# Attention with one division per head output: ones beside the values sum the exponentials

## The chip, the cores and the metric

The kernel runs on one core of a Trainium2 chip. Its time is the device time of one execution in microseconds (us); lower is better. TensorE (PE) multiplies matrices into PSUM, VectorE (DVE), ScalarE (ACT) and GpSimd (POOL) work on tiles, and SyncE (SP) issues most loads. The engines run their own instruction streams in order and wait for each other on semaphores.

## The reference

Two layers of a trunk serve 128 prompt tokens and 512 sample tokens. Each layer has a token-mixing part with four branches, an output projection, and a convolutional feed-forward part. The change lies in the attention branch alone: eight heads, queries and keys of 64 + 32 columns (content and rotary part), values of 64 columns. The 512 sample queries see 640 keys (their own 512 and 128 cached ones), the 128 prompt queries see their own 128 keys.

```
q = (rmsnorm(q_a) @ w_q_b) * SOFTMAX_SCALE
kn, vv = kv_expand(c_kv, w_kv_b)
s = einsum('bqhd,bkhd->bhqk', qn, k_nope) + s_pe
p = softmax(s, axis=-1)
out = einsum('bhqk,bkhd->bqhd', p, v)
branch_a = out.reshape(B, L, MLA_W) @ w_o_mla
```

Everything is float32; the outputs are both groups' tokens and the new compressed keys.

## The kernel before

Tokens lie along the free axis, 644 columns in all: 128 prompt columns, 512 sample columns and padding (REGIONS names the two stretches). Weights of the large products are split by GpSimd into a high and a low part, and TensorE makes three matmuls for each of their tiles.

PSUM is used as four sets of two banks. In the attention stage sets 0 and 1 take scores and the projections of the next pair, set 2 the transposed probabilities, set 3 a head's output. The order of the work is written out by hand, engine by engine; the uses of each set are counted, and `set_full` and `set_empty` hand it to and fro.

Heads are handled in four pairs a layer, three of them in a loop and the last one written out. A pair has ten items, five for each head: four blocks of 128 sample queries with 640 keys, and one block of 128 prompt queries with 128 keys. An item passes through the engines in this way:

- TensorE computes scores into set 0 or 1 (`scores`, L680), two items ahead.
- VectorE takes the negated maximum of each row out of PSUM (`max_item`, L1520).
- ScalarE takes the exponential with that maximum as bias, writes it to `probs` and sums each row into `exp_sum` (`exp_item`, L1010), and frees the set of scores.
- VectorE divides: a reciprocal of the sum, then a product over the row (`normalise_item`, L1525), and signals `probs_ready`.
- TensorE transposes the probabilities block by block into set 2 (`transposes`, L698), and ScalarE copies them to `probs_t` (`copy_item`, L1018).

After the five items of a head, `weighted` (L705) multiplies the values with `probs_t`: five matmuls with 512 moving columns for the sample queries and one with 128 for the prompt queries, the stationary operand being the head's 64 columns of `v_pair`. The result stands in partitions 0 to 63 of set 3; `head_out` (L1532) copies it to the rows of `br` that belong to the head, frees set 3 and counts `attn_ready`. In `pair` the first head's `weighted` stands behind the transposes of item 5, and its `head_out` on VectorE behind item 6, ahead of the maximum of item 8.

In the second half of a pair TensorE also makes the next pair's queries, keys and values (`expand_q`, `expand_k`, `expand_v`), which take sets 0 and 1 as soon as items 8 and 9 have left them; ScalarE copies them out, and VectorE rotates the queries (`expand`, L1506) ahead of the second head's `head_out`. VectorE fills each item of the first three pairs with one tap of a depthwise convolution (`tap`, L1542), and the last pair with a layer norm. GpSimd works meanwhile on the other half of that convolution or splits weights. At the end of the stage ScalarE waits on `attn_ready` (L1077) before it splits `br` for the merge.

Of the kernel before, what the change touches and what calls it, by code (L numbers as in the profile page):

```python
# [55 lines left out]
TOK = SAMPLE0 + DEC_SEQ + 2  # L56
HALF = TOK // 2
REGIONS = ((0, SEQ, 0), (SAMPLE0, DEC_SEQ, 1))
NBLK = 5
BLOCK_COL = [0] + [SAMPLE0 + P * b for b in range(4)]  # L60
KEYS = DEC_SEQ + PAST
NKEY = KEYS + SEQ
# [39 lines left out]
N_PAIRS = HEADS // 2  # L102
# [44 lines left out]
def trunk_kernel(nc, x_in, cond_in, w_ada, w_lin, w_merge, w_pair, params_in, tables_in, ctx_ckv, ctx_kpe, const_in,  # L147
                 y_out, ckv_out, kpe_out):
    with ExitStack() as ctx:
# [30 lines left out]
        mod_g = sb("mod_g", 2 * DC, shape=[DC, 2])  # L180
        small = sb("small", 96)
        var_e, rstd, nw_a, nw_b = (small[:, 8 * i:8 * i + NBLK] for i in range(4))
        neg_max, exp_sum, inv_sum = (small[:, 32 + 2 * i:34 + 2 * i] for i in range(3))
        bn = small[:, 48:48 + 6 * NBLK].rearrange("p (b n) -> p b n", b=NBLK)
        mean_var = small[:, 80:80 + 2 * NBLK].rearrange("p (b n) -> p b n", b=NBLK)
        u0 = end[0]
# [2 lines left out]
        def u(name, start, words, dt=F32, shape=None):  # L189
            assert start % 8 == 0 and start + words <= U_WORDS, (name, start + words, U_WORDS)  # L190
            return sb(name, words, dt, u0 + 4 * start, shape)


        yb = u("yb", 0, DC * TOK, shape=[DC, TOK])

        qa = u("qa", 0, QC * TOK, shape=[QC, TOK])
        ckv = u("ckv", 1936, KVC * NKEY, shape=[KVC, NKEY])
        v_pair = u("v_pair", 3472, NKEY, shape=[6, P])
        q_raw = u("q_raw", 4240, 2 * TOK, shape=[2, TOK])
        q_rot = u("q_rot", 5528, 2 * DEC_SEQ, shape=[2, DEC_SEQ])  # L200
        k_t = u("k_t", 6552, 2 * NKEY, shape=[2, NKEY])
        probs = u("probs", 8088, 2 * KEYS, shape=[2, KEYS])
        probs_t = u("probs_t", 9368, 5 * DEC_SEQ, shape=[5, DEC_SEQ])
        probs_tp = u("probs_tp", 11928, SEQ)
# [9 lines left out]

        br_hi = u("br_hi", 0, 10 * TOK, F32R, shape=[10, TOK])
        br_lo = u("br_lo", 10 * TOK, 10 * TOK, F32R, shape=[10, TOK])
        A_END = 20 * TOK

        br = u("br", A_END, 10 * TOK, shape=[10, TOK])
        conv_x = u("conv_x", A_END + 6440, 2 * 688, shape=[2, 688])  # L220
        conv_tok = u("conv_tok", A_END + 6440, NBLK * 256, shape=[NBLK, 256])
# [3 lines left out]

        mg_hi = u("mg_hi", A_END, DC * TOK, F32R, shape=[DC, TOK])
        mg_lo = u("mg_lo", A_END + DC * TOK, DC * TOK, F32R, shape=[DC, TOK])
        E0 = A_END + 2 * DC * TOK
        sq = u("sq", E0, 2 * TOK, shape=[2, TOK])
        sq_sum = u("sq_sum", E0 + 2 * TOK, TOK)  # L230
        inv_rms = u("inv_rms", E0 + 2 * TOK, TOK)
# [3 lines left out]
        hx = u("hx", E0 + 1936, 2 * TOK, shape=[2, TOK])  # L235
# [26 lines left out]
        def line(s, n, lo=0, hi=P):  # L262

            return pset(s).rearrange("p a b -> p (a b)")[lo:hi, 0:n]

        def region(s, g, lo=0, hi=P):

            return ps[lo:hi, 2 * s + g, 0:(SEQ, DEC_SEQ)[g]]
# [4 lines left out]
        def sem(name):  # L273
            return ctx.enter_context(nc.semaphore(name))
# [49 lines left out]
        v_ready = sem("v_ready")  # L324
        max_ready = sem("max_ready")
        exp_ready = sem("exp_ready")
        probs_ready = sem("probs_ready")
        pt_ready = sem("pt_ready")
        attn_ready = sem("attn_ready")
        br_part = sem("br_part")  # L330
# [18 lines left out]
        def set_use(L, phase, s, k):  # L349

            return L * SET_LAYER[s] + (SET_PRE[s] + SET0[phase][s] + k)
# [123 lines left out]
        def _(pe):  # L475
# [112 lines left out]
            with pe.Fori(0, DEPTH) as L:  # L588
# [108 lines left out]

                def transposes(p, i, use):  # L698
                    pe.wait_ge(set_empty[2], use(2, i) + 1)
                    pe.wait_ge(probs_ready, (L * N_PAIRS + p) * 10 + (i + 1))  # L700
                    for b in range(5 if i % 5 < 4 else 1):
                        last = pe.transpose(ps[:, 4 + b // 4, (b % 4) * P:(b % 4 + 1) * P], probs[:, i % 2, b * P:(b + 1) * P], ident)  # L702
                    last.then_inc(set_full[2], 1)

                def weighted(p, hd, use):  # L705

                    pe.wait_ge(set_empty[3], use(3, hd) + 1)
                    pe.wait_ge(pt_ready, (L * N_PAIRS + p) * 10 + 5 * (hd + 1))
                    if hd == 0:
                        pe.wait_ge(v_ready, L * N_PAIRS + p + 1)  # L710
                    vs = slice(hd * V_HEAD, (hd + 1) * V_HEAD)
                    for b in range(5):
                        pe.matmul(ps[0:V_HEAD, 7, :], v_pair[:, b, vs], probs_t[:, b, :], start=(b == 0), stop=(b == 4))  # L713
                    pe.matmul(ps[0:V_HEAD, 6, 0:SEQ], v_pair[:, 5, vs], probs_tp[:, :], start=True, stop=True).then_inc(set_full[3], 1)

                def pair(p, use, expand_next, between=None):
                    scores(p, 0, use)
# [141 lines left out]
        def _(ac):  # L859
# [64 lines left out]
            with ac.Fori(0, DEPTH) as L:  # L924
# [74 lines left out]
                def expanded_kv(p, use, k):  # L999

                    n = L * N_PAIRS + p
                    ac.wait_ge(set_full[0], use(0, k) + 1)
                    ac.activation(k_t[0:QK_NOPE, 0, :], line(0, NKEY, 0, QK_NOPE), ACT.Copy).then_inc(k_ready, 1)
                    ac.wait_ge(set_full[1], use(1, k) + 1)
                    ac.activation(v_pair[:, :, :].rearrange("p a b -> p (a b)"), line(1, NKEY), ACT.Copy).then_inc(v_ready, 1)
                    ac.wait_ge(v_ready, n + 1)
                    ac.sem_inc(set_empty[1], 1)
                    ac.sem_inc(pw_used, 1)

                def exp_item(p, i, use):  # L1010
                    n, s, keys = (L * N_PAIRS + p) * 10 + (i + 1), i % 2, KEYS if i % 5 < 4 else SEQ
                    ac.wait_ge(max_ready, n)
                    ac.activation(probs[:, s, 0:keys], line(s, keys), ACT.Exp, bias=neg_max[:, s:s + 1],
                                  accum_out=exp_sum[:, s:s + 1]).then_inc(exp_ready, 1)
                    ac.wait_ge(exp_ready, n)
                    ac.sem_inc(set_empty[s], 1)

# [195 lines left out]
        def _(dv):  # L1213
# [166 lines left out]
            with dv.Fori(0, DEPTH) as L:  # L1380
# [125 lines left out]
                def expand(p, use, k):  # L1506
                    n = L * N_PAIRS + p
                    for hd in range(2):
                        dv.wait_ge(q_part, n * 2 + (hd + 1))
                        sample = slice(SAMPLE0, SAMPLE0 + DEC_SEQ)  # L1510
                        rotate(q_rot[64:96, hd, :], q_raw[64:96, hd, sample], q_raw[96:P, hd, sample])
                        dv.drain()
                        dv.sem_inc(q_ready, 1)
                    dv.wait_ge(set_full[0], use(0, k + 1) + 1)
                    dv.tensor_copy(k_t[0:QK_NOPE, 1, :], line(0, NKEY, 64, P)).then_inc(k2_ready, 1)
                    dv.wait_ge(k2_ready, n + 1)
                    dv.wait_ge(k_ready, n + 1)
                    dv.sem_inc(set_empty[0], 1)
# [3 lines left out]
                    dv.wait_ge(set_full[s], use(s, i // 2) + 1)  # L1522
                    dv.tensor_reduce(neg_max[:, s:s + 1], line(s, keys), AX.X, ALU.max, negate=True).then_inc(max_ready, 1)

                def normalise_item(p, i):  # L1525
                    s, keys = i % 2, KEYS if i % 5 < 4 else SEQ
                    dv.wait_ge(exp_ready, (L * N_PAIRS + p) * 10 + (i + 1))
                    dv.reciprocal(inv_sum[:, s:s + 1], exp_sum[:, s:s + 1])
                    dv.drain()  # L1529
                    dv.tensor_scalar(probs[:, s, 0:keys], probs[:, s, 0:keys], inv_sum[:, s:s + 1], None, ALU.mult).then_inc(probs_ready, 1)  # L1530

                def head_out(p, hd, use):  # L1532
                    dv.wait_ge(set_full[3], use(3, hd) + 1)
                    rows = slice(64 * hd, 64 * hd + 64)
                    for c0, m, g in REGIONS:
                        dst = br[rows, p, c0:c0 + m] if isinstance(p, int) else br[rows, bass.ds(p, 1), c0:c0 + m].rearrange("p a b -> p (a b)")
                        dv.tensor_copy(dst, region(3, g, 0, V_HEAD))
                    dv.drain()
                    dv.sem_inc(set_empty[3], 1)
                    dv.sem_inc(attn_ready, 1)  # L1540

                def tap(k):  # L1542

                    dv.scalar_tensor_tensor(out=conv_acc[:, 1, 0:CLEN], in0=conv_x[:, 1, bass.ds(k, CLEN)],
                                            scalar=par[:, bass.ds(k + tap1, 1)], in1=conv_acc[:, 1, 0:CLEN], op0=ALU.mult, op1=ALU.add)

                def pair(p, use, expand_next, between=None):
                    max_item(p, 0, use)
                    for i in range(10):
                        if i + 1 < 10:  # L1550
                            max_item(p, i + 1, use)
                        normalise_item(p, i)
                        if expand_next:
                            tap(p * 10 + (i + 1))
                        if between is not None:
                            between(i)
                        if i == 6:
                            head_out(p, 0, use)
                    if expand_next:
                        expand(p + 1, use, 5)  # L1560
                    head_out(p, 1, use)

                expand(0, lambda s, k: set_use(L, "expand", s, k), 0)
                with dv.Fori(0, N_PAIRS - 1) as p:
                    pair(p, lambda s, k: set_use(L, "pair", s, k) + p * PAIR_USES[s], True)
# [305 lines left out]
```

## Time and profile before

| | before |
|---|---|
| median of three runs | 2735.32 us (2733.73 to 2735.55) |
| the profiled execution | 2733.34 us |
| its span, first to last instruction | 2731.5 us |
| TensorE busy | 2473.2 us (91%) |
| VectorE busy | 1636.3 us (60%) |
| ScalarE busy | 536.3 us (20%) |
| GpSimd busy | 1303.7 us (48%) |
| mean granted TensorE clock | 0.936 |
| attention stages | 233.5 to 413.0 us and 1566.1 to 1747.5 us |

Busy time is the time in which an engine had an instruction of its own running, as a share of the span. An engine can be busy and wait for nobody, or be idle at no cost; what sets the time is read from the waits of the stage at hand. The granted clock is given as a share of TensorE's full clock: 1.00 is 2.4 GHz and 0.50 is 1.2 GHz.

### The profile page before, as it was taken

Reading aid. Unit: us, or ns where it says so; the run is one execution under the profiler, and the core shown is the slowest. Engines: PE = TensorE matmul, PEld = TensorE weight load, DVE = VectorE, ACT = ScalarE, POOL = GpSimd, SP = SyncE. Lnnn points to the kernel's source line nnn. Section 1 sums busy time; section 2 is a strip of 40 time slices with the busy share of each in tenths; the row PEclk is TensorE's granted clock in tenths of the full one; section 3 lists DMA queues with packets and bytes.
Section 4 is the critical chain, followed back from the end, with each engine's and each line's share of the span. In section 5 each row is a group of like instructions: output and inputs, shape, how many; then the busy total and the mean of one; then the engine's idle time right before and its main releaser. Section 6 shows DMA issues by size and latency. Waiting matters only on the chain.

```text
span 2731.5 us, 44570 instructions
## 1 busy us (share of the span) xinstructions
PE 2473.2 (91%) x15092; PEld 2303.1 (84%) x15092; DVE 1636.3 (60%) x2288; ACT 536.3 (20%) x917; POOL 1303.7 (48%) x1232
## 2 busy tenths in 40 slices
PE   7897889999978999999969888899999789999996
PEld 7894449999977998899969745699999688889995
DVE  4558756444347777765473786644451677776655
ACT  1203432110022111112221144311011211111221
POOL 1458304555534544465525761165555244445552
PEclk9998989999978999999969989999999799999998
DMA  5110103333312333222212101133332133332221
GB/s 209 57 53 13 40 8 103 117 117 97 95 43 74 104 106 102 81 72 73 66 30 85 34 10 38 39 121 117 94 114 79 28 105 104 104 103 68 72 70 58
DMA packets 100479, 211.92 MB, mean 78 GB/s; under 512 B 10208, under 2 KB 17824, under 8 KB 100384
## 3 DMA queue, kind: packets, MB, share of 16 engines
q1 hardware_dynamic: 84832, 151.66, 18.9%
q10 hardware_dynamic: 15552, 59.02, 6.0%
q8 instruction: 57, 0.93, 0.1%
q14 instruction: 38, 0.31, 0.0%
HBM read 207.71 MB, written 2.93 MB: 77 GB/s over the span
## 4 chain that ended last, share of the span: by engine, by line
PE 68%; DVE 12%; DVEq 11%; ACT 3%; issue 3%; DMA 1%; ACTq 1%; SPq 0%
PE ps L495 37%; PE ps L838 10%; PE ps L515 6%; DVEq L1263 4%; DVE ada_part L1260 4%; PE ps L713 3%; PE ps L565 3%; DVEq L1668 2%; PE ps L528 2%; PE ps L659 1%; DVEq L1674 1%; DVEq L1529 1%; PE ps L689 1%; PE ps L702 1%; PE ps L579 1%
## 5 line engine op out<-in xcount | busy, mean ns | idle before, releaser
L435 POOL TENSOR_SCALAR w_hi<-w_raw 128x512 fp32r<-128x512 f32 x552 | 371.8, 674 | 1222.0 <-PE ps L495 296.4
L437 POOL TENSOR_TENSOR w_lo<-w_raw,w_hi 128x512 fp32r<-128x512 f32 x552 | 758.7, 1374 | 81.4 <-issue 1.2
L495 PE MATMUL ps<-h_hi,w_hi 128*128 128x322 f32 x2688 | 636.5, 319 | 0.0
L495 PE MATMUL ps<-h_lo,w_hi 128*128 128x322 f32 x2688 | 631.9, 317 | 0.0
L495 PE MATMUL ps<-h_hi,w_lo 128*128 128x322 f32 x2688 | 627.8, 315 | 0.0
L495 PEld LDWEIGHTS ps<-h_lo,w_hi 128*128 128x128 f32 x2688 | 466.9, 194 | 0.0
L495 PEld LDWEIGHTS ps<-h_hi,w_hi 128*128 128x128 f32 x2688 | 465.2, 194 | 1.3 <-issue 1.3
L495 PEld LDWEIGHTS ps<-h_hi,w_lo 128*128 128x128 f32 x2688 | 466.1, 194 | 0.0
L1260 DVE SCALAR_TENSOR_TENSOR ada_part<-ada_raw,cond,ada_part 128x384 f32<-128x384 f32 x448 | 341.5, 803 | 19.3 <-issue 3.4
L1688 DVE TENSOR_TENSOR a_lo<-act,a_hi 128x644 fp32r<-128x644 f32 x88 | 135.3, 1541 | 148.6 <-ACT a_hi L1175 147.6
L1671 DVE SCALAR_TENSOR_TENSOR up_y<-up_x,par,up_y 128x644 f32<-128x644 f32 x176 | 179.3, 1060 | 13.2 <-issue 11.3
L838 PE MATMUL ps<-a_hi,w_hi 128*128 128x322 f32 x704 | 162.8, 313 | 6.7 <-DVE a_lo L1688 6.7
L838 PE MATMUL ps<-a_hi,w_lo 128*128 128x322 f32 x704 | 163.1, 313 | 0.0
L838 PE MATMUL ps<-a_lo,w_hi 128*128 128x322 f32 x704 | 162.8, 312 | 0.0
L1617 DVE SCALAR_TENSOR_TENSOR mtmp<-gate_t,ps 128x644 f32<-128x644 f32 x48 | 39.4, 821 | 173.0 <-ACT gate_t L1106 114.7
L1666 DVE TENSOR_SCALAR up_y<-up_x,par 128x644 f32<-128x644 f32 x88 | 65.1, 782 | 123.1 <-ACT up_x L1157 123.1
L838 PEld LDWEIGHTS ps<-a_hi,w_hi 128*128 128x128 f32 x704 | 119.6, 191 | 8.0 <-DVE a_lo L1688 7.8
L838 PEld LDWEIGHTS ps<-a_hi,w_lo 128*128 128x128 f32 x704 | 119.6, 191 | 0.0
L838 PEld LDWEIGHTS ps<-a_lo,w_hi 128*128 128x128 f32 x704 | 119.5, 191 | 0.0
L1106 ACT ACTIVATE gate_t<-ps,half_gate 128x644 f32<-128x644 f32 x64 | 51.3, 801 | 340.6 <-PE ps L495 337.2
L1223 DVE TENSOR_TENSOR sq_sum<-sq_sum,sq 128x644 f32<-128x644 f32 x38 | 39.3, 1035 | 128.5 <-ACT sq L867 127.0
L1164 ACT ACTIVATE up_t<-up_y 128x644 f32<-128x644 f32 x44 | 32.7, 744 | 414.3 <-DVE up_y L1671 414.3
(200 smaller groups left out, 3492.4 us busy)
## 6 DMA issues: line engine op xcount, KB each, us to landing
w_raw<-in_w_lin_dram SPq DMA_DIRECT2D x360, 256.0 KB, 2.6
ada_raw<-in_w_ada_dram ACTq DMA_DIRECT2D x32, 1536.0 KB, 6.7
w_raw<-in_w_merge_dram SPq DMA_DIRECT2D x144, 256.0 KB, 2.7
ada_pre<-in_w_ada_dram ACTq DMA_DIRECT2D x4, 2048.0 KB, 21.8
w_raw<-in_w_merge_dram SPq DMA_DIRECT2D x48, 128.0 KB, 2.0
pw<-in_w_pair_dram SPq DMA_DIRECT2D x8, 640.0 KB, 3.9
x<-in_x_dram SPq DMA_DIRECT2D x8, 322.0 KB, 6.0
out_y_dram<-x SPq DMA_DIRECT2D x8, 322.0 KB, 2.3
```

Of the source, the lines that this page charges most:

```text
L435: pool.tensor_scalar(w_hi[:, s, 0:n * P], raw, 1.0, 0.0, ALU.mult, ALU.add)
L437: pool.tensor_tensor(w_lo[:, s, 0:n * P], raw, w_hi[:, s, 0:n * P], ALU.subtract).then_inc(w_split[s], 1)
L495: last = pe.matmul(ps[:, 2 * s + j, 0:HALF], w, a[:, j * HALF:(j + 1) * HALF], start=(k == 0 and i == 0), stop=(k == total - 1 and i == 2))
L515: last = pe.matmul(ps[:, 2 * s + j, 0:HALF], w, a[:, j * HALF:(j + 1) * HALF], start=(k == 0 and i == 0), stop=(k == DC - 1 and i == 2))
L565: last = pe.matmul(ps[:, 6, b:b + 1], sq[:, c % 2, BLOCK_COL[b]:BLOCK_COL[b] + P], ones[:, 0:1], start=False, stop=(c == DC - 1 and b == N ...
L713: pe.matmul(ps[0:V_HEAD, 7, :], v_pair[:, b, vs], probs_t[:, b, :], start=(b == 0), stop=(b == 4))
L838: last = pe.matmul(ps[:, 2 * s + j, 0:HALF], w, a[:, j * HALF:(j + 1) * HALF], start=(start and i == 0), stop=(stop and i == 2))
L1260: last = dv.scalar_tensor_tensor(out=acc[:, g, 0:n, :], in0=w, scalar=cond[:, k, g:g + 1], in1=acc[:, g, 0:n, :], op0=ALU.mult, op1=ALU.add)
L1263: dv.drain()
L1666: dv.tensor_scalar(up_y[:, j, :], up_x[:, j, 2:2 + TOK], col("ffn_dw", v, 1), col("ffn_dw_b", v), ALU.mult, ALU.add)
L1671: last = dv.scalar_tensor_tensor(out=up_y[:, j, :], in0=up_x[:, j, 1 + tap:1 + tap + TOK], scalar=col("ffn_dw", v, tap), in1=up_y[:, j, :] ...
L1688: dv.tensor_tensor(a_lo[:, n % 2, :], src, a_hi[:, n % 2, :], ALU.subtract).then_inc(a_ready, 1)
```

## The change

The exponentials go to TensorE as they are. ScalarE no longer sums them, and VectorE no longer divides them; `transposes` waits for `exp_ready`, and `probs_ready` is gone. `v_pair` grows from 128 to 192 columns a block of keys, 64 of the first head, 64 of ones, 64 of the second head, and moves to another place in SBUF; VectorE writes the ones once a layer, and ScalarE's copy of the values leaves them out. `weighted` uses 128 stationary columns: the values and the ones for the first head, the ones and the values for the second. Set 3 then holds a head's output in 64 partitions and, in each of the other 64, the sum of the exponentials. `head_out` takes the reciprocal of these sums over both stretches of columns, drains, and multiplies the output by it on the way to `br`. In the first three pairs a drain stands ahead of each convolution tap.

```
                 def transposes(p, i, use):
-                    pe.wait_ge(probs_ready, (L * N_PAIRS + p) * 10 + (i + 1))
+                    pe.wait_ge(exp_ready, (L * N_PAIRS + p) * 10 + (i + 1))
...
+                    def values_and_ones(b):
+                        return v_pair[:, b, hd:hd + 2, :].rearrange("p a b -> p (a b)")
                     for b in range(5):
-                        pe.matmul(ps[0:V_HEAD, 7, :], v_pair[:, b, vs], probs_t[:, b, :], start=(b == 0), stop=(b == 4))
-                    pe.matmul(ps[0:V_HEAD, 6, 0:SEQ], v_pair[:, 5, vs], probs_tp[:, :], start=True, stop=True)
+                        pe.matmul(ps[:, 7, :], values_and_ones(b), probs_t[:, b, :], start=(b == 0), stop=(b == 4))
+                    pe.matmul(ps[:, 6, 0:SEQ], values_and_ones(5), probs_tp[:, :], start=True, stop=True)
...
-                    ac.activation(v_pair[:, :, :].rearrange("p a b -> p (a b)"), line(1, NKEY), ACT.Copy)
+                    ac.activation(v_pair[:, :, 0:3:2, :], line(1, NKEY).rearrange("p (b h c) -> p b h c", b=6, h=2), ACT.Copy)
...
-                    ac.activation(probs[:, s, 0:keys], line(s, keys), ACT.Exp, bias=neg_max[:, s:s + 1],
-                                  accum_out=exp_sum[:, s:s + 1]).then_inc(exp_ready, 1)
+                    ac.activation(probs[:, s, 0:keys], line(s, keys), ACT.Exp, bias=neg_max[:, s:s + 1]).then_inc(exp_ready, 1)
...
-                def normalise_item(p, i):
-                    dv.wait_ge(exp_ready, (L * N_PAIRS + p) * 10 + (i + 1))
-                    dv.reciprocal(inv_sum[:, s:s + 1], exp_sum[:, s:s + 1])
-                    dv.drain()
-                    dv.tensor_scalar(probs[:, s, 0:keys], probs[:, s, 0:keys], inv_sum[:, s:s + 1], None, ALU.mult).then_inc(probs_ready, 1)
...
                 def head_out(p, hd, use):
                     dv.wait_ge(set_full[3], use(3, hd) + 1)
+                    for c0, m, g in REGIONS:
+                        dv.reciprocal(hx[rows, hd, c0:c0 + m], region(3, g, other, other + 64))
+                    dv.drain()
                     for c0, m, g in REGIONS:
-                        dv.tensor_copy(dst, region(3, g, 0, V_HEAD))
+                        dv.tensor_tensor(dst, region(3, g, lo, lo + 64), hx[rows, hd, c0:c0 + m], ALU.mult)
...
-                        normalise_item(p, i)
                         if expand_next:
+                            dv.drain()
                             tap(p * 10 + (i + 1))
...
+                dv.memset(v_pair[:, :, 1, :], 1.0)
+                dv.drain()
                 expand(0, lambda s, k: set_use(L, "expand", s, k), 0)
```

## Rows read from the trace of the kernel before

**Rows 1.** The page's first line.

```profile
span 2731.5 us, 44570 instructions
```

**Rows 2.** Windows of first halves of middle pairs: stretch, length, busy (instructions), PEclk, DMA.

```profile
284.70:301.12 16.42, 12.59 (x57) 7.51 (x57) 14.43 (x27) 10.98 (x21) 4.36 (x4) 1.00 0.12 40
327.05:347.61 20.56, 16.61 (x59) 10.73 (x58) 17.02 (x26) 10.97 (x21) 9.08 (x8) 0.75 0.40 128
...
sum 75.71, PE 57.69 PEld 36.05 DVE 64.51 ACT 43.82 POOL 27.91; mean PE 14.42 PEld 9.01 DVE 16.13 ACT 10.96 POOL 6.98
```

**Rows 3.** VectorE's timeline in the second pair: start, length, instruction.

```profile
290.60 0.81 DVE L1523 TENSOR_REDUCE small<-ps 128x1 f32<-128x640 f32 x1
291.34 0.15 DVE L1528 RECIPROCAL small<-small 128x1 f32<-128x1 f32 x1
291.57 0.55 DVE L1530 TENSOR_SCALAR probs<-probs,small 128x640 f32<-128x640 f32 x1
...
292.85 0.82 DVE L1523 TENSOR_REDUCE small<-ps 128x1 f32<-128x640 f32 x1
```

**Rows 4.** ScalarE's timeline in the third pair; in brackets the idle time before.

```profile
353.19 0.80 ACT L1013 ACTIVATE probs<-ps,small 128x640 f32<-128x640 f32 x1 [0.18 <-ACT probs_t L1028]
353.88 0.19 ACT L1013 ACTIVATION_READ_ACCUMULATOR probs<-ps,small 128x1 f32 x1
354.31 0.70 ACT L1028 ACTIVATE probs_t<-ps 128x640 f32<-128x640 f32 x1 [0.23 <-PE ps L702]
```

**Rows 5.** TensorE's timeline in the third and fourth pair.

```profile
339.68 1.91 PE L689 MATMUL ps<-k_t,q_rot 96*128 96x512 f32 x2
...
342.88 1.91 PE L689 MATMUL ps<-k_t,q_rot 96*128 96x512 f32 x2
...
347.54 4.50 PE L713 MATMUL ps<-probs_t,v_pair 128*64 128x512 f32 x10
...
406.43 6.17 PE L713 MATMUL ps<-probs_t,v_pair 128*64 128x512 f32 x10 [0.46 <-ACT probs_tp L1031]
```

**Rows 6.** Window of one microsecond in that later weighted sum.

```profile
407.00:408.00 1.00, 1.00 (x3) 0.23 (x2) 0.00 (x0) 0.00 (x0) 0.00 (x0) 0.50 0.00 0
```

**Rows 7.** Single lines of the kernel: ns min/median/max, first and last start.

```profile
L713 PE MATMUL ps<-probs_t,v_pair x160: 592/592/1116, 257.2 to 1746.6; 128*64 128x512 f32 x160
L1528 DVE RECIPROCAL small<-small x80: 147/154/166, 239.0 to 1738.2; 128x1 f32<-128x1 f32 x80
```

**Rows 8.** Groups by line and shape: busy us, mean ns of one, idle before.

```profile
L659 PE MATMUL ps<-qa,pw 128*128 128x512 f32 x96 | 43.8, 592 | 0.0
L1537 DVE COPY br<-ps 64x512 f32 x12 | 8.1, 674 | 0.0
L1487 DVE TENSOR_TENSOR hx<-ps,tables 128x512 f32<-128x512 f32 x4 | 2.7, 679 | 0.0
L1460 DVE MEMSET br<- 128x2 f32 x8 | 0.5, 60 | 0.0
```

**Rows 9.** Timeline of the second pair's second half.

```profile
305.94 0.88 DVE L1537 COPY br<-ps 64x128 f32 x2 [2.58 <-PE ps L714]
...
309.69 0.49 PE L659 MATMUL ps<-qa,pw 128*128 128x128 f32 x2 [0.15 <-ACTq L1016]
```

**Rows 10.** Timeline at the first two changes of pair.

```profile
284.34 0.88 DVE L1537 COPY br<-ps 64x128 f32 x2 [0.44 <-DVE k_t L1515]
287.47 0.80 ACT L1013 ACTIVATE probs<-ps,small 128x640 f32<-128x640 f32 x1
...
324.50 0.88 DVE L1537 COPY br<-ps 64x128 f32 x2 [2.21 <-PE ps L714]
...
329.94 0.80 ACT L1013 ACTIVATE probs<-ps,small 128x640 f32<-128x640 f32 x1
```

**Rows 11.** Timeline of the last pair's second half.

```profile
398.89 0.88 DVE L1537 COPY br<-ps 64x128 f32<-64x128 f32 x2 [3.68 <-PE ps L714]
...
402.01 0.80 ACT L1013 ACTIVATE probs<-ps,small 128x640 f32<-128x640 f32 x1 [0.47 <-DVE small L1523]
```

More of the change, by code:

```diff
@@ L182, in trunk_kernel @@
         var_e, rstd, nw_a, nw_b = (small[:, 8 * i:8 * i + NBLK] for i in range(4))
-        neg_max, exp_sum, inv_sum = (small[:, 32 + 2 * i:34 + 2 * i] for i in range(3))
+        neg_max = small[:, 32:34]
         bn = small[:, 48:48 + 6 * NBLK].rearrange("p (b n) -> p b n", b=NBLK)
@@ L194, in trunk_kernel @@
         yb = u("yb", 0, DC * TOK, shape=[DC, TOK])
+        A_END = 20 * TOK
+        E0 = A_END + 2 * DC * TOK
         qa = u("qa", 0, QC * TOK, shape=[QC, TOK])
         ckv = u("ckv", 1936, KVC * NKEY, shape=[KVC, NKEY])
-        v_pair = u("v_pair", 3472, NKEY, shape=[6, P])
+        v_pair = u("v_pair", E0 + 5792, 6 * 3 * V_HEAD, shape=[6, 3, V_HEAD])
         q_raw = u("q_raw", 4240, 2 * TOK, shape=[2, TOK])
@@ L216, in trunk_kernel @@
         br_lo = u("br_lo", 10 * TOK, 10 * TOK, F32R, shape=[10, TOK])
-        A_END = 20 * TOK
         br = u("br", A_END, 10 * TOK, shape=[10, TOK])
@@ L227, in trunk_kernel @@
         mg_lo = u("mg_lo", A_END + DC * TOK, DC * TOK, F32R, shape=[DC, TOK])
-        E0 = A_END + 2 * DC * TOK
         sq = u("sq", E0, 2 * TOK, shape=[2, TOK])
@@ L326, in trunk_kernel @@
         exp_ready = sem("exp_ready")
-        probs_ready = sem("probs_ready")
         pt_ready = sem("pt_ready")
@@ L710, in weighted @@
                         pe.wait_ge(v_ready, L * N_PAIRS + p + 1)
-                    vs = slice(hd * V_HEAD, (hd + 1) * V_HEAD)
+                    def values_and_ones(b):
+                        return v_pair[:, b, hd:hd + 2, :].rearrange("p a b -> p (a b)")
                     for b in range(5):
-                        pe.matmul(ps[0:V_HEAD, 7, :], v_pair[:, b, vs], probs_t[:, b, :], start=(b == 0), stop=(b == 4))
-                    pe.matmul(ps[0:V_HEAD, 6, 0:SEQ], v_pair[:, 5, vs], probs_tp[:, :], start=True, stop=True).then_inc(set_full[3], 1)
+                        pe.matmul(ps[:, 7, :], values_and_ones(b), probs_t[:, b, :], start=(b == 0), stop=(b == 4))
+                    pe.matmul(ps[:, 6, 0:SEQ], values_and_ones(5), probs_tp[:, :], start=True, stop=True).then_inc(set_full[3], 1)
                 def pair(p, use, expand_next, between=None):
@@ L1004, in expanded_kv @@
                     ac.wait_ge(set_full[1], use(1, k) + 1)
-                    ac.activation(v_pair[:, :, :].rearrange("p a b -> p (a b)"), line(1, NKEY), ACT.Copy).then_inc(v_ready, 1)
+                    ac.activation(v_pair[:, :, 0:3:2, :], line(1, NKEY).rearrange("p (b h c) -> p b h c", b=6, h=2), ACT.Copy).then_inc(v_ready, 1)
                     ac.wait_ge(v_ready, n + 1)
@@ L1523, in max_item @@
                     dv.tensor_reduce(neg_max[:, s:s + 1], line(s, keys), AX.X, ALU.max, negate=True).then_inc(max_ready, 1)
-                def normalise_item(p, i):
-                    s, keys = i % 2, KEYS if i % 5 < 4 else SEQ
-                    dv.wait_ge(exp_ready, (L * N_PAIRS + p) * 10 + (i + 1))
-                    dv.reciprocal(inv_sum[:, s:s + 1], exp_sum[:, s:s + 1])
-                    dv.drain()
-                    dv.tensor_scalar(probs[:, s, 0:keys], probs[:, s, 0:keys], inv_sum[:, s:s + 1], None, ALU.mult).then_inc(probs_ready, 1)
                 def head_out(p, hd, use):
                     dv.wait_ge(set_full[3], use(3, hd) + 1)
-                    rows = slice(64 * hd, 64 * hd + 64)
+                    lo, other = 64 * hd, 64 * (1 - hd)
+                    rows = slice(lo, lo + 64)
+                    for c0, m, g in REGIONS:
+                        dv.reciprocal(hx[rows, hd, c0:c0 + m], region(3, g, other, other + 64))
+                    dv.drain()
                     for c0, m, g in REGIONS:
                         dst = br[rows, p, c0:c0 + m] if isinstance(p, int) else br[rows, bass.ds(p, 1), c0:c0 + m].rearrange("p a b -> p (a b)")
-                        dv.tensor_copy(dst, region(3, g, 0, V_HEAD))
+                        dv.tensor_tensor(dst, region(3, g, lo, lo + 64), hx[rows, hd, c0:c0 + m], ALU.mult)
                     dv.drain()
```

## The prediction

> **What bounds the kernel now.** The page comes first: a span of 2731.5 us [rows 1], beside the execution's own 2733.3 us, 2.0 us under the median of the runs, 2735.3. The sum below is made against 2733.3. The page's slices show the two attention stages as the stretches where TensorE (PE) loses its even rate; the change touches nothing else, so I read only these, pair by pair. A pair has a first half (from its first scores to the first weighted sum) and a second half, where the next pair's projections fill TensorE.
>
> The windows of the four middle pairs' first halves: they take 75.7 us in all, and even in the one where TensorE's granted clock stays at 1.00 it is busy only 12.6 of 16.4 us while VectorE (DVE) is busy 14.4 [rows 2]. VectorE's timeline says why: maximum, reciprocal, division of the probabilities and one convolution tap follow each other without a gap, 2.25 us from one maximum to the next [rows 3]. ScalarE (ACT) needs less: exponential 0.80, the read of its accumulator 0.19, copy 0.70, with 0.18 between them [rows 4]. TensorE needs 3.2 us for an item at half clock [rows 5]: where it has stood idle the granted clock reads 0.50, the 1.2 GHz level [rows 6], and then TensorE itself is the limit. So VectorE ends the waits at full clock, TensorE at half clock.
>
> **Part by part.** *Removed from each of 80 items:* one reciprocal (0.15) and one scaling (0.55) on VectorE, which TensorE's transposes waited for, and ScalarE's accumulator read (0.19). From start to start the two VectorE steps hold 0.23 and 0.47 us, so an item falls there from 2.25 to 1.55 us, 1.65 with the drain that now stands before the tap [rows 3]. ScalarE is next: 0.80 + 0.18 + 0.70 + 0.18 = 1.86 us [rows 4]. For the full-clock pair that gives: first exponential over at 288.3 [rows 10], the second at 289.15, three full items and the short one later 296.1, transposes by 296.9; the weighted sum starts at about 297 where it was at 301.1. Its first half falls from 16.4 to 12.3 us. Where a pair begins at half clock two items cost 3.2 instead of 1.86: 12.3 + 2.7 = 15.0, taken as 15.5 because GpSimd's weight splitting meets some taps. Four times that is 62 against 75.7 [rows 2]: -13.7 us. In the first pair of a layer GpSimd's convolution holds up the taps, and in the last the layer norm sits on VectorE, so I take back only the 0.70 us of four items each: -2.8 in four halves, -11.2. First halves together: -25 us.
>
> *The matmuls of the weighted sum* now fill 128 stationary columns, not 64. A 512-column matmul with 128 stationary columns has a mean of 592 ns [rows 8], which is also the median of the present one with 64 [rows 7], and the ones are part of the same instructions: nothing. *The scattered copy of the values* reads and writes as many elements: nothing, and up to 1 us a pair would be under the pair change's table load. *The memset of the ones,* 384 columns ahead of the first rotation, and a drain: at most a copy's rate, 0.5 us, twice: +1.
>
> *Added to each of 16 head outputs:* two reciprocals over 128 and 512 columns out of PSUM, a drain, and two products in place of two copies. The products cost what the copies cost (679 against 674 ns for 512 columns [rows 8]; both copies together 0.88 us [rows 9]). The reciprocals are the open price, because the kernel has only a reciprocal of one column, 147 to 166 ns [rows 7]. Below: a one-input pass over 640 columns takes 0.55 us, so at most 0.86 ns a column [rows 3], and as dear as the copy it replaces it would be 0.88 us for both. Above: of its median of 154 ns [rows 7] at most 94 can belong to the column, since the shortest instruction of the engine takes 60 [rows 8]; 640 columns would then be 60 us. No row leans to either end: a column of 1 ns or of 8 ns both hide in the spread of 147 to 166. A price known only between 0.86 and 94 is taken near the middle of that scale, the root of the product, 9.0; I take 8 ns. Then the two cost 1.2 + 4.25 = 5.4 us, and a head output 5.4 + 0.1 + 0.9 = 6.4 us instead of 0.88.
>
> The Trainium skill (VectorE: DVE Perf Modes, the section Walkthrough: the 8-slice pipeline in each mode) says that Reciprocal is an iterative divide with a repeat count of 8. If that means eight passes over a column, an estimate by the Trainium skill with the copy's 1 ns for a pass is 8 ns a column and the sum is the one below; if the eight are spread over the slices, a column costs one pass and the first rival holds. No run here shows which.
>
> What waits for a head output: on VectorE the next maximum is queued behind it. *Second half:* the head output starts at 305.94; behind it come the maximum of item 8, its exponential, and the next query projection at 309.69, which needs that item's PSUM set [rows 9]. Now 305.94 + 6.4 + 0.2 + 0.82 + 0.1 + 0.8 + 0.1 = 314.4 (output, gap, maximum, gap, exponential, gap), and +4.6 us in six pairs, +27.6. TensorE then stands for some five us, and comes back cold: ten weighted matmuls after such a wait took 6.17 us against 4.50 [rows 5], so +1.7 six times, +10.2. *Pair change:* the head output starts at 324.50, the next pair's first exponential at 329.94 [rows 10], held by its table load; now 324.5 + 6.4 + 0.15 + 0.82 + 0.1 = 332.0, +2.0. In the first pair 284.34 and 287.47 [rows 10] give in the same way +4.3. Mean 3.15, six times: +18.9. *Last pair:* head output at 398.89, item 8's exponential at 402.01 [rows 11], then 406.4, +4.4; the steps after it are 0.8 shorter without divisions, so the second weighted sum starts +3.6 later, on a clock colder by about 1 us, and the last head output, which the merge's first splits wait for, is 5.5 longer: +10.1, twice, +20.2.
>
> Sum: -25 + 27.6 + 10.2 + 18.9 + 20.2 + 1 = +53; 2733.3 + 53 = 2786 us.
>
> **The rivals.** *A reciprocal column costs one pass.* Both reciprocals 0.88 us, a head output 1.9 us. Item 8's maximum then comes at 305.94 + 2.1 and its exponential when ScalarE is ready anyway; the pair change has 5.4 us of room for 1.9; in the last pair one us saved on items meets one us more in the output. What is left is the first halves, with TensorE hardly cooled: 4 x 13.2 = 53 against 75.7, and -11.2, and +1: -33, 2701 us. For it: nothing in the row of one column speaks against it. Against it: only that the row allows a hundred times as much. It decides below about 3.7 ns a column (2.7 us for the pair of reciprocals), where six second halves at +1.9, six pair changes at +0.4, two last pairs at +3.5 and some cold restarts make up the gain.
>
> *A price near that point:* 3 to 4.5 ns a column, and the time lies between 2720 and 2745.
>
> *The first halves give nothing back,* because TensorE, stopped twice a pair, runs them at half clock: six items at its 3.2 us [rows 5] and the start are the 20 us of today's slower ones. With 8 ns a column that is 2786 + 25 = 2811 us. For it speaks a half that already reads 0.75 [rows 2]; against it, that the clock came back within one weighted sum [rows 5].
>
> **How the numbers follow.** The case summed here 0.60, the half-clock one 0.10, the price near the balance 0.07, the cheap column 0.23. The likeliest gives 2786 us, its own range with 7 to 9.5 ns and cold restarts of 1 to 3 us is 2760 to 2815. Signs are split 7 to 3, so the range must reach into the cheap case: 2700 to 2825 leaves out about half of that case and the far end of the half-clock one, under 2 in 10. From 0.2% (5.5 us, about what a measurement of this kernel tells from no change): faster 0.26 (the cheap column and part of the balance), same 0.04, slower 0.70.
>
> **What would show it.** The groups of the reciprocals at the head output: 512 columns at about 4.2 us mean my price, at 0.7 the rival. The item period on VectorE in the middle pairs should be set by ScalarE at 1.9 us at full clock. The query projection behind the first head output should start some 8.4 us after the head output began, not 3.75, with TensorE idle before it and a granted clock of 0.50 behind. The weighted matmuls should keep 592 ns. What makes the prediction wrong is above all the reciprocal's price; next, TensorE's clock in the first halves.

## The result, and the profile after

The changed kernel takes 2777.28 us (median of four runs, 2776.06 to 2780.39) against 2734.53 us for the kernel before in the same measurement: a ratio of 1.0159, 95% interval 1.0142 to 1.0177. It is slower, as forecast, by less than forecast (2786 us). The profiled execution took 2776.71 us, 43.4 us more than the profiled one before (2733.34).

The page's first line, and under it VectorE's groups of the new head output by line and shape (busy us, mean ns of one | idle before):

```profile
span 2774.9 us, 44284 instructions
...
L1528 DVE RECIPROCAL hx<-ps 64x512 f32<-64x512 f32 x16 | 52.6, 3290 | 0.0
L1528 DVE RECIPROCAL hx<-ps 64x128 f32<-64x128 f32 x16 | 15.3, 955 | 54.1 <-PE ps L713 53.4 <-DVE k_t L1513 0.6
L1532 DVE TENSOR_TENSOR br<-ps,hx 64x512 f32 x12 | 8.2, 680 | 0.0
L1532 DVE TENSOR_TENSOR br<-ps,hx 64x128 f32 x12 | 3.5, 288 | 2.2 <-issue 2.2
```

The open price can be read here. From 128 to 512 columns the reciprocal grows by 3290 - 955 = 2335 ns, 6.08 ns a column; the product on the same shapes grows by 392 ns, 1.02 a column. Both reciprocals run in 4.16 us, and a head output, from its first reciprocal to the end of its products, takes some 5.25 us where it took 0.88 [rows 9].

The same windows as in [rows 2], first scores to first weighted sum of the four middle pairs:

```profile
282.92:303.99 21.07, 14.14 (x56) 8.98 (x57) 15.61 (x18) 10.32 (x14) 4.77 (x4) 0.84 0.09 31
334.71:354.19 19.48, 15.07 (x58) 9.76 (x57) 14.27 (x17) 10.33 (x14) 8.83 (x8) 0.82 0.42 135
...
sum 81.07, PE 58.45 PEld 37.50 DVE 59.51 ACT 41.30 POOL 27.10; mean PE 14.61 PEld 9.37 DVE 14.88 ACT 10.32 POOL 6.77
```

They are longer, not shorter: 81.07 against 75.71 us, and the one that ran at a granted clock of 1.00 now reads 0.84. Yet at full clock the items themselves did become shorter. VectorE's timeline late in the first of these windows, where [rows 3] showed 2.25 us from one maximum to the next, and ScalarE's beside it:

```profile
299.93 0.82 DVE L1521 TENSOR_REDUCE small<-ps 128x1 f32<-128x640 f32 x1 [0.59 <-PE ps L689]
300.98 0.90 DVE L1539 SCALAR_TENSOR_TENSOR conv_acc<-conv_x,par,conv_acc 128x655 f32<-128x655 f32 x1 [0.23 <-issue]
301.80 0.82 DVE L1521 TENSOR_REDUCE small<-ps 128x1 f32<-128x640 f32 x1
```

```profile
300.48 0.70 ACT L1026 ACTIVATE probs_t<-ps 128x640 f32<-128x640 f32 x1 [0.58 <-PE ps L700]
301.37 0.79 ACT L1012 ACTIVATE probs<-ps,small 128x640 f32<-128x640 f32 x1 [0.19 <-ACT probs_t L1026]
```

One maximum follows the other after 1.87 us. The exponential starts right behind ScalarE's own copy, 0.62 us after its maximum was ready; VectorE has no slack either, since between the two maxima it is idle only for the 0.23 us of the drain. What is lost stands ahead of the items, at the change of pair (timeline, first change of the first layer):

```profile
282.85 4.16 DVE L1528 RECIPROCAL hx<-ps 64x128 f32<-64x128 f32 x2 [0.32 <-DVE k_t L1513]
282.92 1.12 PE L687 MATMUL ps<-k_t,q_rot 96*128 96x512 f32 x2
...
289.78 0.79 ACT L1012 ACTIVATE probs<-ps,small 128x640 f32<-128x640 f32 x1 [4.12 <-DVE small L1521]
...
290.67 2.07 PE L687 MATMUL ps<-k_t,q_rot 96*128 96x512 f32 x2 [5.33 <-ACTq L1014]
```

and the first scores of the same pair in the kernel before:

```profile
284.53 1.02 PE L689 MATMUL ps<-k_t,q_rot 96*128 96x512 f32 x2
```

TensorE had the scores of items 0 and 1 ready and then stood for 5.33 us: their maxima are queued behind the head output on VectorE. The first exponential starts 6.9 us after the pair's first scores (282.92); before it was 2.9 us (284.53 to 287.47 [rows 10]). At the second change it starts 4.4 us after them, before 2.9. The scores behind the wait take 2.07 us; from there to 295.63 the granted clock reads 0.51, and from 295.63 to the weighted sum 1.00. In the second half the same queue holds the query projection (timeline of the second pair, and a window over what follows):

```profile
308.71 4.17 DVE L1528 RECIPROCAL hx<-ps 64x128 f32<-64x128 f32 x2 [3.10 <-PE ps L713]
...
313.06 0.88 DVE L1532 TENSOR_TENSOR br<-ps,hx 64x128 f32 x2 [0.18 <-issue]
314.31 0.82 DVE L1521 TENSOR_REDUCE small<-ps 128x1 f32<-128x640 f32 x1 [0.37 <-issue]
315.17 0.79 ACT L1012 ACTIVATE probs<-ps,small 128x640 f32<-128x640 f32 x1 [3.82 <-DVE small L1521]
...
316.06 5.13 PE L657 MATMUL ps<-qa,pw 128*128 128x128 f32 x12 [3.78 <-ACTq L1014]
```

```profile
316.06:321.10 5.04, 5.04 (x13) 3.00 (x14) 2.20 (x4) 1.07 (x2) 0.00 (x0) 0.67 0.00 0
```

From the head output to the projection it is 7.35 us, where it was 3.75 [rows 9]; TensorE stands for 3.78 of them, and the projection behind it runs at a granted clock of 0.67 on average.

And one wait that I had not seen. At the change to the last pair TensorE transposes one block of the convolution before the scores, and for that it waits for a signal that VectorE gives behind the head output:

```profile
388.79 0.68 PE L760 MATMUL ps<-const,conv_acc 128*128 128x128 f32 x2 [3.22 <-DVEq L1564]
389.27 1.92 PE L687 MATMUL ps<-k_t,q_rot 96*128 96x512 f32 x2
```

The scores behind it take 1.92 us, the half-clock time of [rows 5].

Where the 43.4 us lie, from the starts of scores and weighted sums in both timelines, both layers together: first halves of the first pairs -12.7, of the middle pairs +5.1, of the last pairs +0.4; from a pair's first to its second weighted sum, in the six pairs of the loop, +31.3; from there to the next scores +6.1; from the first to the second weighted sum of the last pairs +6.8; what remains is +6.4, 3.0 behind the last weighted sum of each layer and 0.4 ahead of the first scores. (The windows of [rows 2] are 0.2 us shorter in all than the stretches from these starts, hence +5.1 and not 5.4.)

### The profile page after: what moved, and what is told of

It is laid out like the page before. It is cut to its first block, busy times and chain, and to the rows that moved or that the text cites. A ratio compares the mean times of both kernels' runs of the same rounds, so it can differ in the third digit from the quotient of the medians.

```text
span 2774.9 us, 44284 instructions
## 1 busy us (share of the span) xinstructions
PE 2479.4 (89%) x15092; PEld 2317.8 (84%) x15092; DVE 1647.6 (59%) x2162; ACT 528.3 (19%) x837; POOL 1305.3 (47%) x1232
## 4 chain that ended last, share of the span: by engine, by line
PE 69%; DVEq 12%; DVE 12%; issue 3%; ACT 3%; DMA 1%; ACTq 0%; SPq 0%
PE ps L493 38%; PE ps L837 10%; PE ps L513 6%; DVEq L1261 4%; DVE ada_part L1258 3%; PE ps L563 2%; PE ps L712 2%; DVEq L1665 2%; PE ps L526 2%; DVEq L1529 2%; PE ps L687 2%; PE ps L657 2%; DVEq L1671 1%; PE ps L700 1%; DVEq L1548 1%
## 5 line engine op out<-in xcount | busy, mean ns | idle before, releaser
L1668 DVE SCALAR_TENSOR_TENSOR up_y<-up_x,par,up_y 128x644 f32<-128x644 f32 x176 | 179.2, 1059 | 13.2 <-issue 11.3
L687 PE MATMUL ps<-k_t,q_rot 96*128 96x512 f32 x128 | 86.9, 767 | 49.4 <-ACTq L1014 28.1
```

The costliest lines, as they stand in the source:

```text
L687: pe.matmul(ps[:, 2 * s, :], q_rot[0:QK, hd, j * P:(j + 1) * P], k_t[0:QK, hd, 0:DEC_SEQ], start=True, stop=True)
L1668: last = dv.scalar_tensor_tensor(out=up_y[:, j, :], in0=up_x[:, j, 1 + tap:1 + tap + TOK], scalar=col("ffn_dw", v, tap), in1=up_y[:, j, :] ...
```

## The experiments

The runs differ in few stages. This table has the first layer's, from the starts in the timelines (us; s scores, w1 and w2 the first and second head's weighted sum, three values for the three pairs of the loop):

```
               s to w1            w1 to w2             w2 to next s       last pair: s to w1, w1 to w2
before         23.7 16.5 20.5     19.9 18.6 18.6       7.4 7.4  7.7       20.4 12.3
changed        17.1 21.1 19.5     24.5 23.5 24.0       7.4 7.2 11.1       20.8 16.0
undivided      17.2 15.5 15.1     18.3 18.3 18.2       7.2 7.2  7.4       18.3 11.8
late_head      17.1 21.2 16.6     18.3 18.3 18.2       9.9 7.2 11.1       21.1 12.6
warm           18.1 20.2 17.9     21.9 21.9 21.9       7.2 7.2 10.9       19.2 16.0
twice          18.0 25.1 23.7     28.1 28.5 27.8       7.5 7.2 15.3       19.3 20.6
staged         18.9 16.7 15.1     18.3 18.9 19.4       7.2 7.2  7.8       19.1 12.5
```

### undivided: the change without its division

```
-                    for c0, m, g in REGIONS:
-                        dv.reciprocal(hx[rows, hd, c0:c0 + m], region(3, g, other, other + 64))
-                    dv.drain()
...
-                        dv.tensor_tensor(dst, region(3, g, lo, lo + 64), hx[rows, hd, c0:c0 + m], ALU.mult)
+                        dv.tensor_copy(dst, region(3, g, lo, lo + 64))
```

> The changed kernel without its division: both reciprocals are left out and the product is a copy, so the heads' outputs stay undivided; ones, wide products and undivided exponentials stay. Theory A (the reciprocals' 4.16 us stand on the path at nearly every head output, and drag TensorE's clock with them): a head output falls from 5.25 to 0.9 us, 16 times some 4.3 us and some of the half clock come back: 2690 to 2710 us. Theory B (the loss is TensorE's own, from the wide products and the slower clock they leave): little comes back, over 2745 us. Theory C (undivided exponentials give back little by themselves): about the time of the kernel before, 2725 to 2740 us.

2693.50 us, a ratio of 0.9858 (0.9843 to 0.9873) to the kernel before. Theory A holds, B and C fall: all but the division is worth 40 us, and the division costs 84 us, more than the 70 us that 16 outputs of 4.35 us last. The windows of its middle pairs' first halves:

```profile
277.39:292.88 15.49, 12.22 (x58) 7.68 (x57) 12.48 (x15) 10.03 (x14) 12.25 (x9) 1.00 0.14 43
318.34:333.47 15.13, 12.21 (x58) 7.66 (x57) 11.34 (x13) 10.32 (x14) 7.15 (x6) 1.00 0.43 139
...
sum 61.17, PE 48.84 PEld 30.70 DVE 47.61 ACT 40.71 POOL 39.05; mean PE 12.21 PEld 7.67 DVE 11.90 ACT 10.18 POOL 9.76
```

All four run at a clock of 1.00 and the sum is 61.17 us. My working had 62, but as four times 12.3 us at full clock and 3.2 more, most of it for a start at half clock, which none of these windows has. So the gain in the items is real, and in the changed kernel it is covered up by the waits ahead of them.

### wide: the kernel before with the wide products alone

```
-                        pe.matmul(ps[0:V_HEAD, 7, :], v_pair[:, b, vs], probs_t[:, b, :], start=(b == 0), stop=(b == 4))
+                        pe.matmul(ps[:, 7, :], v_pair[:, b, :], probs_t[:, b, :], start=(b == 0), stop=(b == 4))
...
-                        dv.tensor_copy(dst, region(3, g, 0, V_HEAD))
+                        dv.tensor_copy(dst, region(3, g, 64 * hd, 64 * hd + 64))
```

> The kernel before with one part of the change alone: the weighted products take all 128 columns of the pair's values as stationary operand, and the head output copies the 64 rows of its own head. Theory A: TensorE's price goes by the moved columns, not by the stationary ones: no change, within 0.2% of the kernel before (2728 to 2739 us). Theory B: the wide load shows, 16 head outputs with 6 products each, 53 ns longer load each: at least 5 us more.

2729.75 us, 0.9988 (0.9979 to 0.9997), which is within 0.2%: the width costs nothing. The weight loads do become longer, but none of them is waited for (groups of the wide kernel, then of the kernel before):

```profile
L712 PEld LDWEIGHTS ps<-probs_t,v_pair 128*128 128x128 f32 x160 | 33.0, 212 | 37.5 <-issue 37.2
```

```profile
L713 PEld LDWEIGHTS ps<-probs_t,v_pair 128*64 128x64 f32 x160 | 21.7, 144 | 46.0 <-issue 46.0
```

### late_head: the first head output behind the last maxima

```
-                        if i == 6:
+                        if i == 8:
                             head_out(p, 0, use)
```

> The changed kernel with a pair's first head output moved on VectorE from behind the tap of item 6 to behind that of item 8, so that the maxima of items 8 and 9 no longer stand behind it. Theory A with a queue (it costs because maxima and so the query projection wait behind it): the query projections start some 4 us earlier, and the rotation of the next pair's queries is what the output now delays; I expect 12 to 24 us less, 2753 to 2765 us. Rival (VectorE's sum sets the pair, so the place does not matter): within 5 us of 2777 us.

2740.09 us, 1.0025 (1.0016 to 1.0035): 37 us less than the changed kernel, half as much again as the most I expected, with the same instructions. The query projection no longer waits for the output (timeline):

```profile
309.02 0.28 DVE L1521 TENSOR_REDUCE small<-ps 128x1 f32<-128x128 f32 x1
309.53 0.90 DVE L1539 SCALAR_TENSOR_TENSOR conv_acc<-conv_x,par,conv_acc 128x655 f32<-128x655 f32 x1 [0.23 <-issue]
310.45 4.17 DVE L1528 RECIPROCAL hx<-ps 64x128 f32<-64x128 f32 x2
...
311.42 1.88 PE L657 MATMUL ps<-qa,pw 128*128 128x512 f32 x4
```

In the table the stage from w1 to w2 falls to 18.3 us, that of the kernel without division. Over both layers this stage gives 34.7 us in the six pairs of the loop, and 6.9 more in the last pairs. I had expected some 4 us for each of the six, and the rotation of the next pair's queries to be delayed instead; of the three changes of pair only the first became longer by it (9.9 us), in both layers together by 4.7. In the first layer the third pair's first half, too, is 2.9 us shorter, at a clock of 1.00 where the changed kernel's read 0.82; in the second layer it is only 0.3 us shorter.

```profile
326.81:343.44 16.63, 12.20 (x58) 7.65 (x57) 13.85 (x16) 10.27 (x14) 8.50 (x8) 1.00 0.44 140
```

So it is the place in VectorE's queue that costs in the second half, not VectorE's sum; the rival falls. The second head's output still holds the second pair's first half at 21.2 us, and the convolution's block at 11.1.

### warm: filling TensorE's wait

```
                         elif expand_next:
+                            if i == 8:
+                                for _ in range(4):
+                                    pe.matmul(ps[:, 3, :], ident, qa[:, 0, 0:512], start=True, stop=True)
                             expand_q(p + 1, i - 8, use, 5)
```

> The changed kernel with four extra products of 128 stationary and 512 moved columns on TensorE (their sums are read by nobody), issued in the first three pairs of a layer between the transposes of item 7 and the query projection of the next pair, into a bank that is free then: they fill the wait that the head output makes there with some 3.5 us of work. If the half clock behind that wait costs by itself (the cold-clock term of the prediction, 1.7 us in each of six pairs), the query projection runs at full clock and the time falls by 5 to 10 us, to 2767 to 2772. Rival (the projection is not on the path that ends the pair, or the clock falls at another wait as well): within 3 us of 2777 us.

2761.35 us, 1.0104 (1.0089 to 1.0120): 16 us less than the changed kernel, though TensorE has more to do, and more than the 5 to 10 us that I expected. The wait is as long, but it is filled (timeline):

```profile
309.38 3.60 PE L726 MATMUL ps<-qa,const 128*128 128x512 f32 x8
```

```profile
313.32 3.51 PE L657 MATMUL ps<-qa,pw 128*128 128x128 f32 x12 [0.34 <-ACTq L1017]
```

```profile
314.00:319.50 5.50, 5.50 (x24) 3.15 (x23) 1.75 (x2) 2.36 (x6) 0.00 (x0) 1.00 0.00 0
```

The projection runs in 3.51 us, not 5.13, at a clock of 1.00. From w1 to w2 the three pairs of a layer fall to 21.9 us, by 2.6, 1.6 and 2.1 in either layer: 12.8 us in all, where my cold-clock term was 10.2. About 3.1 us of the 16 are left for other stages. What remains of the stage over the undivided kernel, 3.6 us a pair, is the wait itself.

### twice: the reciprocals done twice

```
                     for c0, m, g in REGIONS:
                         dv.reciprocal(hx[rows, hd, c0:c0 + m], region(3, g, other, other + 64))
                     dv.drain()
+                    for c0, m, g in REGIONS:
+                        dv.reciprocal(hx[rows, hd, c0:c0 + m], region(3, g, other, other + 64))
+                    dv.drain()
```

> The changed kernel with each head's two reciprocals done twice, one pair behind the other, with a drain between: 4.2 us more of VectorE in each of 16 head outputs. Theory A (all of it stands on the path): 16 x 4.2 = 67 us more, 2835 to 2850 us. Rival (part of it falls into waits that VectorE has anyway): the middle outputs of the last pair and the outputs behind which the clock is already slow hide some, 2800 to 2825 us.

2849.25 us, 1.0421 (1.0404 to 1.0438): 72 us more than the changed kernel, for 67 us more of VectorE. In sum all of it stands on the path, as theory A has it, with some 5 us on top; the rival falls. With the undivided kernel this makes three points: nothing, 4.35 and 8.55 us more at a head output than copies give 2693.5, 2777.3 and 2849.3 us, 19 and 17 us for each microsecond at 16 outputs. Straight between the first two, the balance with the kernel before would lie at 2.1 us more than the copies (40 / 84 x 4.35), an estimate: about half the price measured.

### pool_pow: the division on GpSimd

```
+                    for c0, m, g in REGIONS:
+                        dv.tensor_copy(stage[:, c0:c0 + m], region(3, g))
...
+                        for c0, m, g in REGIONS:
+                            pool.tensor_tensor(br[lo:lo + 64, p, c0:c0 + m], stage[other:other + 64, c0:c0 + m],
+                                               minus_one[other:other + 64].broadcast_to([64, m]), ALU.pow)
```

> The changed kernel with the division of the first three pairs of a layer moved to GpSimd, which is idle behind its convolution: VectorE copies the head's output and its sums to a tile in SBUF (as long as the copies of the kernel before, some 0.97 us), GpSimd raises the sums to the power -1 and multiplies. The last pair keeps VectorE's reciprocals. Theory A: 12 head outputs lose some 4.3 us each on the path and the clock gives some 10 us: 2705 to 2730 us, as long as GpSimd's power takes under some 15 us for a head. If it takes over 25 us, VectorE waits for the tile, and the time is over 2777 us. Theory B: about 2777 us.

3757.20 us, 1.3749 (1.3727 to 1.3771). The power takes 102.6 us for a head, 160 ns a column (group, then timeline):

```profile
L477 POOL TENSOR_TENSOR br<-stage,small 64x128 f32<-64x128 f32 (+1 forms) x24 | 1231.3, 51316 | 13.3 <-DVEq L1551 12.8 <-issue 0.5
```

```profile
288.51 102.64 POOL L477 TENSOR_TENSOR br<-stage,small 64x128 f32<-64x128 f32 x2 [0.24 <-issue]
```

That is the second branch of the expectation, and it tells nothing on theory A against B: the price on GpSimd covers up everything else.

### staged: one reciprocal for both heads, where VectorE waits

```
+                    for c0, m, g in REGIONS:
+                        dv.tensor_copy(out_rows(p, lo, lo + 64, c0, m), region(3, g, lo, lo + 64))
+                        dv.tensor_copy(sums[lo:lo + 64, c0:c0 + m], region(3, g, other, other + 64))
...
+                def divide(p, lo=0, hi=P):
+                    for c0, m, g in REGIONS:
+                        dv.reciprocal(sums[lo:hi, c0:c0 + m], sums[lo:hi, c0:c0 + m])
...
-                        if i == 6:
+                        if i == 6 and not first:
+                            divide(p - 1)
+                        if i == 8:
                             head_out(p, 0, use)
```

> A version meant to keep both gains, with the same arithmetic. A head's output and its sums are copied from PSUM to SBUF (four copies, some 1.94 us instead of 5.25 us), the first head's behind the tap of item 8 as in the late-head version. One reciprocal over 128 partitions then serves both heads of a pair (a column costs the same whether 64 or 128 partitions hold it), and it is done one pair later, behind the tap of item 6, where VectorE waited 4.2 us for TensorE's weighted products in the late-head version. In the last pair the first head is divided while TensorE does the second head's weighted products. Theory A: against the late-head version (2740 us) 3.3 us less at six pair changes, up to 3 us less at the six first heads, 0.9 us more at the deferred division: 2705 to 2725 us, faster than the kernel before. Rival (the deferred division lengthens the stage where it is put, about as much as it took before): 2735 us and over.

2714.08 us, 0.9930 (0.9916 to 0.9943): faster than both kernels, 63 us under the changed one, in the middle of the range. Groups of its reciprocals:

```profile
L1539 DVE RECIPROCAL sums<-sums 128x512 f32<-128x512 f32 x6 | 19.8, 3293 | 0.0
L1550 DVE RECIPROCAL sums<-ps 64x512 f32<-64x512 f32 x2 | 6.6, 3290 | 0.0
L1539 DVE RECIPROCAL sums<-sums 64x512 f32<-64x512 f32 x2 | 6.6, 3288 | 0.0
```

128 partitions cost what 64 do, and a source in SBUF what one in PSUM does. The middle first halves are back at 16.7 and 15.1 us, the last change of pair at 7.8. Some 20 us remain to the undivided kernel, 23.5 between the two profiled executions. Part of them, 6.2 us, lies in the second halves of the second and third pair, where the deferred division now stands (18.9 and 19.4 against 18.3 in the first layer, 19.3 and 21.7 in the second). The larger part, 14 us, lies behind the last weighted sum of the two layers: the second head of the last pair is still divided there, with nothing left to hide it, and the two reciprocals alone take 4.17 us in each layer (timeline, end of the first layer's stage):

```profile
401.43 4.17 DVE L1550 RECIPROCAL sums<-ps 64x128 f32<-64x128 f32 x2 [4.45 <-PE ps L714]
405.67 0.90 DVE L1553 TENSOR_TENSOR br<-ps,sums 64x128 f32<-64x128 f32 x2
```

## Why the prediction was right, and where its sizes were off

The terms beside what the traces show, both layers (us against the kernel before):

| term | predicted | measured |
|---|---|---|
| first halves of the first pairs | -5.6 | -12.7 |
| first halves of the middle pairs, with the late first exponential (four changes) | -13.7 + 12.6 = -1.1 | +5.1 |
| first halves of the last pairs, with the late first exponential (two changes) | -5.6 + 6.3 = +0.7 | +0.4 |
| from a second weighted sum to the next scores | 0 | +6.1 |
| second halves: the wait, and the clock behind it | 27.6 + 10.2 = +37.8 | +31.3 |
| last pairs: second weighted sum and end | +20.2 | 6.8 + 6.4 = +13.2 |
| ones | +1 | within the rest (378 ns each) |
| sum | +53 | +43.4 |

**The mechanism was right.** The head output stands on VectorE in front of the maximum of item 8 and in front of the next pair's first maxima; late_head takes the first of these queues away, and the stage from w1 to w2 falls back to the 18.3 us of the kernel without division. The query projection starts 7.35 us after the head output (predicted 8.4, before 3.75), behind a wait of TensorE and on a slowed clock. An item takes 1.9 us at full clock, the period predicted for ScalarE. VectorE was to need only 1.65, but with the drain it needs 1.87 itself, so no run tells which of the two sets the period. The matmuls' width costs nothing, as wide shows.

**The price of a reciprocal column was mis-sized:** 6.08 ns, not the 8 taken between bounds of 0.86 and 94. With bounds a factor of a hundred apart, that 8 came within a third of it is luck. With 5.25 for 6.4 us the wait of a second half is 4.6 - 1.15 = 3.45 us, and with the 2.1 us that warm shows for the clock, 5.6 for the predicted 6.3; measured are 5.2. The last pair has two outputs on its path and loses 2.3 us a layer by it, 4.6 of the 7.0 by which its term was too large. The changes of pair would cost 12.0 and not 18.9. With the measured price, then, the prediction's own sum comes to about +35 us, 9 under what was measured: that the total came within 10 us, too, is in part luck, a price too high against first halves and a wait that were too low. What the Trainium skill (VectorE: DVE Perf Modes, section Walkthrough: the 8-slice pipeline in each mode) says of Reciprocal, an iterative divide with a repeat count of 8, was weighed in the prediction as eight passes or as one. The rows show neither: 6.08 against the product's 1.02 ns a column is six times. The price was far enough from one pass for the cheap-column rival to fall.

**The rival of the price near the balance** was also too high: I put the balance at 3.7 ns a column, 2.7 us for both reciprocals. By the estimate above, an output 2.1 us longer than copies, less some 0.2 us for the gap ahead of the products, it lies near 1.9 us for the two. The loss per microsecond, 19 us at 16 outputs, is larger than I had it; part of it is the clock, since filling one wait a pair brings back 16 us (warm). (The sum of the cheap-column rival comes to 2700 us, not 2701.)

**The first halves of the middle pairs were sized too short**, and this is the step that failed most clearly. I had 12.3 us for one at full clock and, with a start at half clock and GpSimd's work, 15.5. Those of undivided run at a clock of 1.00 and still take 15.1 to 15.5 us, so that 61.17 meets my 62 is luck. The items in its timelines are slower than I had them: 8.6 and 9.0 us from the end of the second exponential to the end of the sixth, where I had 6.95, and 1.8 from there to the weighted sum, where I had 0.9. In the changed kernel the late exponential comes on top, 4.0 us at the first change and 1.5 at the second (predicted 4.3 and 2.0), and the half clock behind TensorE's wait. Over the undivided kernel the two halves of the first layer are 9.9 us longer; by subtraction 4.4 of them are left for the clock, an estimate.

**The rival of the half clock** (first halves give nothing back) is half right: the middle halves gave nothing back, but not because TensorE ran them at half clock throughout. In the first one the clock is at half for some 5 us and then at 1.00, and the window reads 0.84; the rest is the wait for VectorE and the items' own length.

**The wait at the last change of pair** was missed: `conv_to_tokens`, which transposes the convolution's block, needs the convolution's end, signalled behind the head output, and it stands ahead of the scores on TensorE. From w2 to the next scores it costs 3.4 us in each layer.

**The first pair** gave 6.7 and 6.1 us, not 2.8. In the kernel before VectorE works there beside GpSimd's convolution, and its scaling takes longer than the 0.55 us of [rows 3] (timeline of the first pair):

```profile
242.46 0.89 DVE L1530 TENSOR_SCALAR probs<-probs,small 128x640 f32<-128x640 f32 x1
243.28 1.46 DVE L1544 SCALAR_TENSOR_TENSOR conv_acc<-conv_x,par,conv_acc 128x655 f32<-128x655 f32 x1
...
254.24 1.87 DVE L1530 TENSOR_SCALAR probs<-probs,small 128x640 f32<-128x640 f32 x1
```

So removing it was worth more than the 0.70 us that I took back for an item. In the first layer every scaling of 128x640 with no GpSimd instruction beside it takes 0.55 us. That GpSimd is the cause I read from these rows; no run takes it away alone. The 7.1 us that the first pairs gave beyond the forecast hide part of the 12.3 by which the middle first halves and the stretch from a second weighted sum to the next scores were rated too low.

## What to carry to other kernels

Dividing once at the end saves work per item, but where an engine works through one queue in order, a long instruction that replaces many short ones costs what stands behind it: here 84 us for 70 us of division, against 40 us saved. Find the place in the queue where the engine waits anyway, before choosing a cheaper instruction: moving the output by two items brought back 37 us, and copying it out early and dividing later made the change a gain. Count the clock at each place where TensorE will stand, not only at the first.

## What the runs showed of the hardware that was not expected

- A reciprocal on VectorE took 6.08 ns a column over 177 ns (955 for 128, 3290 for 512), whether 64 or 128 partitions held it and whether it read PSUM or SBUF; a product took 1.02 ns a column.
- GpSimd's power of 640 columns took 102.6 us, 160 ns a column.
- Four products a pair whose sums nobody reads, 3.6 us of work in place of a wait of 3.8 us, made the kernel 16 us faster: the projection behind them ran at a granted clock of 1.00 instead of 0.67.
- VectorE's scaling of 128x640 took 0.55 us with GpSimd idle and 0.89 to 1.87 us in the first half of the first pair, beside GpSimd's convolution.
